# A new issue order for layer 0 and the join, and masked products ahead of state products in the output step

## What was changed

The lists of all four engines are given anew for layer 0 and the join; only the PE list's ends are shown. The steps are the same ones. In outputs0 the masked products (own) of the four blocks of a bank are now all issued first, and then all state products (terms). Before, a block took its own and its terms together, in turning order. The start and stop flags now stand at the first and the last product of the whole bank instead of at those of each block.

```diff
@@ -101,48 +101,48 @@
 ORDER = {
     "PE": """
-        h04 h06 h05 h03 h01 h02 h07 h00 h24 h25 h21 h26 h22 h20 h27 b00 h23 a00 a02 v04 g020 b02 v05 g000 q00 v00 h12 h14 h13 h15 h16 h17 h11 h10 g100 a10 q01
-        b01 a01 v03 S0000 b10 T001 v01 b11 q02 v02 S0010 l42 T000 l41 T011 S0110 m10 g010 q10 K000 a12 b12 a11 K011 T010 S0100 T020 K001 v13 v10 K010 K020 q12
...
-        R501 O510 Jb0 O511 J01 J00 R510 n01 J11 J10 J20 R511 H25 H27 J21 H23 J30 H22 J31 J40 J41 H21 J51 J50 J60 J61 H20 H04 J70 J71 H26 H24 H00 H02 H06 H03
-        H07 H05 H01 H17 H15 H14 H10 H16 H13 H11 H12
...
+        h22 h26 h25 h20 h00 h27 h02 h21 h23 h04 h24 h07 h03 h05 h01 h06 a02 v05 b00 v00 v04 a00 q00 g020 b02 h15 h14 h16 h13 h12 h17 h10 h11 g100 b10 q01 b01
...
+        Ja0 R501 Jb1 Jb0 n00 J01 J00 J10 R511 J11 R510 J20 J21 H23 J31 H25 J30 J41 J40 J50 J51 H20 J60 H01 H24 H26 H07 H00 J61 J70 J71 H22 H03 H06 H27 H21 H04
+        H02 H05 H17 H16 H13 H15 H12 H10 H11 H14
...
@@ -712,6 +712,7 @@
                     pe.wait_ge(*d_s0.at(("S", p, q, d, s)))
                     pe.wait_ge(*g_s.at(("K", p, q, d)))
                 g, vc = values0(p, s)
+                sums = []
                 for j in range(4):
                     b = q * 4 + j
                     out = bank[:, j * 128:(j + 1) * 128]
@@ -723,9 +724,13 @@
                         elif b in n:
                             terms.append((Sn2[d][hr, n.index(b), :], qt[d][q][hr, j * 128:(j + 1) * 128]))
                     own = [(v0[g % 2][:, b, vc:vc + 128], PT[d][q][s][:, j * 128:(j + 1) * 128]) for d in range(2)]
-                    turn = own + terms if j % 2 == 0 else terms + own
-                    for t, (st, r) in enumerate(turn):
-                        mm = eng.matmul(out, lhsT=st, rhs=r, start=t == 0, stop=t == len(turn) - 1)
+                    sums.append((out, own, terms))
+                for out, own, terms in sums:
+                    for t, (st, r) in enumerate(own):
+                        mm = eng.matmul(out, lhsT=st, rhs=r, start=t == 0 and out is sums[0][0], stop=False)
+                for out, own, terms in sums:
+                    for t, (st, r) in enumerate(terms):
+                        mm = eng.matmul(out, lhsT=st, rhs=r, start=False, stop=t == len(terms) - 1 and out is sums[3][0])
                 mm.then_inc(*p_o0.up(e))
 
             def statistics0(e):
```

More of the change, by code:

```diff
@@ L103 @@
     "PE": """
-        h04 h06 h05 h03 h01 h02 h07 h00 h24 h25 h21 h26 h22 h20 h27 b00 h23 a00 a02 v04 g020 b02 v05 g000 q00 v00 h12 h14 h13 h15 h16 h17 h11 h10 g100 a10 q01
-        b01 a01 v03 S0000 b10 T001 v01 b11 q02 v02 S0010 l42 T000 l41 T011 S0110 m10 g010 q10 K000 a12 b12 a11 K011 T010 S0100 T020 K001 v13 v10 K010 K020 q12
-        g110 O000 q11 S0210 S0200 T021 l40 O010 g120 b21 K021 T100 R010 a21 K100 v14 T111 O020 m11 T110 a20 S1100 S1110 v15 R000 S1000 q22 K110 b20 a22 b22
-        K111 T101 g200 q21 S1210 K101 S1010 T120 S1200 m12 q20 O110 b31 T121 v12 K120 K121 T211 v11 O100 S2110 g210 g220 S2100 a30 T210 a31 T201 R110 T200
@@ L108 @@
[L108 to L111, removed]
@@ L112 @@
-        k51 R420 O400 m04 O410 O411 O401 S5201 R411 g511 T521 T520 g521 S5200 g510 K520 K521 S5210 g500 S5001 T500 g520 S5211 g501 R421 T501 S5110 m05 O520
-        O521 S5111 S5011 T511 R520 K500 R400 n10 R521 n11 n00 T510 S5000 K511 K501 J81 J80 S5010 S5101 K510 J90 J91 O500 R410 R401 S5100 Ja1 O501 Ja0 R500 Jb1
-        R501 O510 Jb0 O511 J01 J00 R510 n01 J11 J10 J20 R511 H25 H27 J21 H23 J30 H22 J31 J40 J41 H21 J51 J50 J60 J61 H20 H04 J70 J71 H26 H24 H00 H02 H06 H03
-        H07 H05 H01 H17 H15 H14 H10 H16 H13 H11 H12
+        h22 h26 h25 h20 h00 h27 h02 h21 h23 h04 h24 h07 h03 h05 h01 h06 a02 v05 b00 v00 v04 a00 q00 g020 b02 h15 h14 h16 h13 h12 h17 h10 h11 g100 b10 q01 b01
@@ new lines @@
+        a01 v01 q02 l42 l40 T000 a10 b11 g000 T001 v03 S0010 m10 v10 v02 g110 l41 T011 S0000 b12 S0110 g010 K001 T021 K011 a11 q11 T010 K000 a12 K010 S0100
+        q10 K021 q12 S0210 S0200 m11 T020 O000 O010 a21 R000 a20 R010 K020 q21 b21 v15 S1100 T111 S1110 T100 S1000 O020 v11 g120 a22 T101 K111 b22 b20 T110
+        g200 T120 K100 K110 S1210 v14 v13 R020 S1010 S1200 K120 g210 T121 K101 q22 q20 O110 v12 O100 K121 m12 g220 a31 T211 T210 b31 a30 S2110 S2000 T200 v21
+        O120 S2100 R110 K200 K210 T201 v20 K211 R100 g320 b30 v25 S2010 T220 a32 K201 b32 T221 S2210 q30 m13 K220 R120 y40 K221 S2200 O210 O200 q31 g410 q32
@@ new lines @@
+        g300 S3000 g310 T300 z41 v24 O220 v23 k40 T311 S3110 R210 z40 S3010 R200 K311 T301 k41 q40 S3100 T310 y42 g420 K300 v22 S3200 g400 K310 T321 K301 y41
+        q42 z42 T320 R220 K321 k42 O310 q41 S3210 K320 O300 v34 T400 v35 y50 S4001 O320 v30 z50 k50 v31 S4111 T411 S4000 y52 g421 S4110 K400 S4010 v32 T421
+        S4011 k52 K411 T420 K421 z52 v33 T401 z51 R300 S4210 q50 S4211 K420 R320 y51 S4201 T410 q52 K401 g401 R310 S4200 K410 q51 S4101 S4100 O421 g411 g521
+        O420 O411 g511 T520 S5200 O410 S5201 O401 k51 m04 R420 R411 K520 S5210 T521 O400 g500 S5211 g510 g520 K521 T511 g501 S5001 S5110 S5111 O521 O520 R421
@@ L116 @@
+        m05 R521 S5010 T501 S5100 R410 K511 S5000 R520 n11 T500 n10 R401 T510 K500 S5101 K501 S5011 n01 K510 J81 R400 J80 J91 O500 J90 R500 O501 Ja1 O511 O510
+        Ja0 R501 Jb1 Jb0 n00 J01 J00 J10 R511 J11 R510 J20 J21 H23 J31 H25 J30 J41 J40 J50 J51 H20 J60 H01 H24 H26 H07 H00 J61 J70 J71 H22 H03 H06 H27 H21 H04
+        H02 H05 H17 H16 H13 H15 H12 H10 H11 H14
     """,
     "ACT": """
-        h06 h04 h02 h00 h24 h20 h22 b00 h26 a00 L001 L000 s5 s7 s6 v04 s4 v05 e1 a02 b02 g000 q00 g020 v00 h12 h14 h16 h10 g100 X000 L020 L021 X001 b01 a01
@@ L119 @@
[L119 to L126, removed]
@@ L127 @@
-        O501 R500 R501 Ya Y9 O510 Yb O511 R510 n01 Y0 R511 Y1 Y2 H22 Y3 Y4 Y5 H20 H04 Y6 H26 H00 Y7 H24 H02 H06 H14 H10 H16 H12
+        h26 h22 h00 h20 h02 h04 h24 h06 a02 v05 L020 v00 s5 s6 s7 s4 e1 a00 b00 v04 q00 g020 b02 h12 h14 h10 h16 L001 L000 L021 g100 b01 q01 X001 L011 X000
+        b10 q02 a01 l42 v01 L101 L010 T000 X011 l40 X021 b11 a10 g000 v03 L100 L111 T001 X020 A00 X010 v10 T011 v02 l41 g110 b12 X100 g010 a11 T010 T021 q11
+        a12 A02 L121 q10 q12 L120 L110 O000 T020 X111 O010 R000 X110 R010 a20 a21 q21 b21 L210 v15 O020 X101 L211 L200 X120 T111 T100 A10 X121 T101 v11 g120
@@ new lines @@
+        a22 T110 b20 b22 T120 g200 X211 v14 A12 R020 v13 X210 L201 q22 q20 g210 T121 O110 L220 O100 L221 X200 X201 v12 g220 T211 a31 T210 b31 a30 L300 T200
+        X220 O120 A20 v21 X221 R110 L311 R100 v20 A22 T201 X300 g320 v25 b30 T220 b32 a32 T221 q30 L301 L321 L320 L310 R120 O200 X301 y40 X311 q31 O210 q32
+        g410 g310 g300 A30 L400 T300 z41 O220 L411 v24 v23 k40 T311 X310 z40 R210 R200 T301 X320 k41 q40 L401 T310 X321 y42 g420 T321 v22 g400 X400 A32 y41
+        L420 z42 k42 q42 T320 R220 q41 O310 L410 X411 O300 X401 y50 T400 v35 v34 L500 X420 L421 v30 O320 v31 k50 z50 T411 X421 A40 y52 g421 v32 T421 X410 A42
@@ L128 @@
+        k52 z52 L520 T420 v33 R300 T401 z51 L521 X520 q50 y51 T410 R320 q52 g401 L501 R310 O421 X521 q51 L511 g411 O411 O420 g521 g511 L510 A52 O401 T520 X501
+        O410 k51 X511 R420 O400 R411 T521 X500 g500 T511 g510 g520 g501 X510 O521 O520 A50 R421 R521 T501 R520 R410 n11 T500 R401 n10 T510 R400 n01 O500 Y8
+        O501 O511 R500 R501 Y9 O510 Ya n00 Yb R511 Y0 R510 Y1 Y2 Y3 H20 Y4 H00 H24 Y5 Y6 H26 H22 Y7 H04 H06 H02 H16 H12 H14 H10
     """,
     "DVE": """
-        h05 h01 h03 h07 h21 h27 h25 h23 X000 c5 c6 c4 c7 X001 h17 h13 h11 h15 M000 X020 M001 S0000 X011 M011 X021 X010 S0010 X101 M020 X100 X111 M010 M021
@@ L131 @@
[L131 to L138, removed]
+        h25 h27 h21 h23 h03 h01 h07 h05 X020 c4 c6 c7 c5 h15 h11 h13 h17 X001 X000 X021 M001 M000 X011 X010 M011 M021 X101 m10 S0010 X100 X111 M020 M010 S0000
@@ new lines @@
+        S0110 K011 K001 K000 K010 K021 S0100 X121 S0200 S0210 M100 m11 X110 M111 O000 O010 M110 X120 K020 S1000 S1100 O020 X210 M101 S1110 K111 M120 M121 X211
+        K100 S1210 K110 S1010 X200 K101 S1200 K120 X201 M211 M210 O110 K121 O100 X220 M200 m12 X221 M201 S2110 S2000 X300 S2100 O120 M220 K200 K210 K211 M221
+        S2010 K201 X311 S2210 K220 K221 m13 S2200 X301 M300 O200 X310 X321 O210 S3000 M311 X320 M301 O220 X400 S3110 S3010 K311 M310 X411 S3100 M320 K300 M321
+        S3200 K310 K301 K321 X420 X401 M400 K320 O310 S3210 O300 S4001 M411 M401 X410 X421 O320 S4111 S4000 M420 M421 S4110 K400 S4011 S4010 K411 K421 M410
@@ new lines @@
+        X520 S4210 S4211 K420 S4201 X521 K401 X500 S4200 K410 S4101 O421 S4100 X501 M520 O411 O420 X511 S5200 X510 M521 S5201 O410 O401 M511 m04 K520 M501
+        S5210 O400 M500 K521 S5211 S5110 S5001 S5111 M510 O521 O520 m05 S5100 S5010 S5000 K511 K501 S5011 K500 S5101 J80 J81 K510 Y8 J91 N8 J90 Y9 O501 Ja1
+        O500 Ja0 Ya O511 O510 N9 Jb1 Jb0 Yb J01 Na J00 Y0 J10 Nb J11 Y1 N0 J20 J21 H23 Y2 H25 J31 N1 J30 Y3 N2 J41 J40 N3 Y4 J50 J51 Y5 J60 N4 H07 H01 J61 Y6
+        N5 J70 J71 Y7 N6 H03 H27 N7 H21 H05 H17 H13 H15 H11
```

(10 more changed lines are left out.)

## What the kernel has to compute

```python
def chunk_gated_linear(q, k, v, log_g, s0):
    ...
    o_intra = jnp.einsum('bntsh,bnshv->bnthv', scores, vc)
    ...
    o_inter = jnp.einsum('bnthk,bnhkv->bnthv', q_dec, s_prev)
    o = (o_intra + o_inter).reshape(b_, t, h, v.shape[-1])
    return o, s_final

def bidir_scan(q, k_pair, v, lg_pair, s0):
    flip = lambda a: a[:, ::-1]
    o_f, s_f = chunk_gated_linear(q, k_pair[0], v, lg_pair[0], s0[:, 0])
    o_b, s_b = chunk_gated_linear(flip(q), flip(k_pair[1]), flip(v), flip(lg_pair[1]), s0[:, 1])
    return o_f + flip(o_b), jnp.stack([s_f, s_b], axis=1)

def reference(...):
    for l in range(DEPTH):
        h_c = rms_norm(x_c, norm_w[l]) * (1.0 + sc_c) + sh_c
        h_l = rms_norm(x_l, norm_w[l]) * (1.0 + sc_l) + sh_l
        if l % 2 == 0:
            out_c, st_a, st_b = even_mixer(h_c, ...)   # HGRN2: 4 heads, state 128x128; GLA: 4 heads, state 64x128
            ...
        else:
            out_c, st_c = odd_mixer(h_c, ...)
            ...
        x_c = x_c + g_c * out_c
        x_l = x_l + g_l * out_l
```

## Baseline

| What | Value |
|---|---|
| Time, median of 3 | 686.96 us |
| Time of the profiled execution | 683.67 us |
| Its span on the slowest core | 682.1 us |
| TensorE matmul (PE) busy | 601.9 us (88%) |
| ScalarE (ACT) busy | 475.1 us (70%) |
| VectorE (DVE) busy | 444.6 us (65%) |
| GpSimd (POOL) busy | 246.2 us (36%) |
| Granted TensorE clock by core | 0.976 to 0.982 |

### Its profile

One profiled execution on the slowest core, in us unless ns is written; L12 is line 12 of the kernel. 1 busy time (PEld: TensorE's weight loads), 2 busy tenths in 40 slices (PEclk: granted clock), 3 DMA queues, 4 the chain that ended last, 5 costly groups with the idle time before them and its releaser, 6 DMA issues.

```text
span 682.1 us, 14136 instructions; the slowest of 8 cores (676.4 to 682.1 us)
## 1 busy us (share of the span) xinstructions
PE 601.9 (88%) x4528; PEld 357.4 (52%) x4528; DVE 444.6 (65%) x777; ACT 475.1 (70%) x839; POOL 246.2 (36%) x302
## 2 busy tenths in 40 slices
PE   0029999989999999999997699999999999998895
PEld 0026566647665765544543456665656656455442
DVE  0304667679889888976785842655647566566876
ACT  2608998989999987764652814767667685667685
POOL 6000318537375655325410003042331423404374
PEclk9999999999999999997998799999999999998998
DMA  8999508740653323527789394221517226235544
GB/s 233 192 169 227 101 1 127 114 94 15 126 104 86 56 63 52 100 48 201 211 252 228 111 151 78 56 48 55 113 36 147 47 55 109 57 100 166 190 168 180
DMA packets 41796, 79.56 MB, mean 117 GB/s; under 512 B 3534, under 2 KB 28778, under 8 KB 38908
## 3 DMA queue, kind: packets, MB, share of 16 engines
q0 software_dynamic: 7408, 40.16, 32.7%
q1 hardware_dynamic: 34316, 38.50, 18.1%
HBM read 90.47 MB, written 22.04 MB: 165 GB/s over the span
## 4 chain that ended last, share of the span: by engine, by line
PE 71%; DMA 10%; DVE 8%; issue 5%; ACT 5%; POOL 1%; DVEq 0%; ACTq 0%; SPq 0%; POOLq 0%
PE P L622 20%; DMA mem<-ada_w 6%; PE P L799 6%; PE S L622 5%; PE O L622 4%; PE P L753 4%; DMA mem<-x 3%; PE Y L622 2%; PE Y L753 2%; PE O L638 2%; PE X L622 2%; PE O L893 2%; PE X L753 2%; PE Y L859 2%; PE S L871 2%
## 5 line engine op out<-in xcount | busy, mean ns | idle before, releaser
L622 PE MATMUL P<-hT,mem 128*128 128x512 bf16 x688 | 162.2, 383 | 3.4 <-ACT mem L1209 2.0
L622 PEld LDWEIGHTS P<-hT,mem 128*128 128x128 bf16 x688 | 66.1, 99 | 77.9 <-issue 10.0
L1910 POOL TENSOR_TENSOR mem<-mem 128x512 bf16<-128x512 f32 x24 | 27.7, 1156 | 138.6 <-ACT mem L1248 132.2
L1807 POOL TENSOR_TENSOR xe<-mem,zero 128x8 f32<-128x8 f32 x36 | 11.8, 334 | 110.0 <-DVE mem L1468 109.7
L1630 DVE TENSOR_TENSOR mem<-P,mem 128x512 bf16<-128x512 f32 x32 | 21.9, 683 | 40.9 <-PE P L622 40.9
L1468 DVE TENSOR_TENSOR_SCAN mem<-consts_sb,mem 128x516 f32<-128x516 f32 x36 | 46.0, 1276 | 3.7
L799 PE MATMUL P<-mem,hT 128*128 128x256 bf16 x384 | 45.3, 273 | 0.2 <-DVE mem L1633 0.2
L799 PEld LDWEIGHTS P<-mem,hT 128*128 128x128 bf16 x384 | 37.5, 98 | 5.3 <-issue 0.5
L1880 POOL TENSOR_TENSOR ogT<-ogT,mem 128x512 bf16<-128x512 bf16 x24 | 30.6, 1282 | 26.4 <-ACT mem L1159 26.2
L1652 DVE TENSOR_TENSOR mem<-S,mem 128x512 bf16<-128x512 f32 x48 | 32.7, 684 | 11.3 <-PE S L871 11.2
L1005 ACT ACTIVATE mem<-mem 128x1024 bf16<-128x1024 f32 x17 | 17.9, 1054 | 30.7 <-DVE mem L1562 29.0
(11 more groups left out here) (394 smaller groups left out, 1531.4 us busy)
## 6 DMA issues: line engine op xcount, KB each, us to landing
mem<-ada_w POOLq DMA_DIRECT2D x12, 1024.0 KB, 13.0
y<-mem SPq DMA_DIRECT2D x14, 512.0 KB, 6.2
mem<-x POOLq DMA_DIRECT2D x3, 2048.0 KB, 18.9
mem<-w_h POOLq DMA_DIRECT2D x6, 1024.0 KB, 10.2
mem<-x SPq DMA_DIRECT2D x12, 512.0 KB, 5.9
mem<-w_h POOLq DMA_DIRECT2D x8, 768.0 KB, 8.7
mem<-w_v POOLq DMA_DIRECT2D x8, 512.0 KB, 8.9
mem<-w_o POOLq DMA_DIRECT2D x4, 1024.0 KB, 12.0
```

The lines of the kernel that those rows point to most:

```text
L622: mm = eng.matmul(bank[:, :], lhsT=W[:, kc, c0:c0 + 128], rhs=hT[:, kc, tok0:tok0 + 512], start=kc == 0, stop=kc == 7)
L1910: eng.tensor_tensor(out=rs1, in0=r1[n % 2], in1=gates(h)[:, p * 512:(p + 1) * 512], op=ALU.mult).then_inc(*g_w.up((h, p)))
```

## A guess before measuring

TensorE was taken to bound layer 0. From 686.96 us, 3.5 us for the output step and 0.5 us for the lists were subtracted, giving about 683.0 us, with a range of 677.5 to 688.5 us.

## Measured

Faster: a run takes 1.7% less time than it did.

The kernel after the change takes 674.12 us (median of 4 runs, 673.63 to 674.5), against 685.86 us for the kernel before, timed beside it (median of 4, 683.92 to 687.06). The ratio is 0.9831, with a 95% interval of 0.9803 to 0.986: 11.7 us faster, where 4 were forecast. Of most kernels some executions run slower, with a lower granted clock on some of the cores, and these are left out of all the times given here.

The account below looks back on a forecast made before the run.

Parts of the forecast that it names:

- The output step gives the surest gain, about 3.5 us.: Output step at layer 0's GLA pairs: fewer height changes save an estimated 0.3 us in each of 12 steps.
- TensorE is busy for 172.4 of 180 us: Layer 0, 100 to 280 us: work taken off TensorE shortens the span almost in full, unless a wait replaces it.
- The lists win 0.5 us.: New lists in layer 0 and join: win some of 10.9 us of TensorE stops, lose some; counted at 0.5 us.
- the stop of 3.8 us: Join: TensorE's first stop, waiting for a block added to x, hangs on a reload that took 12.65 us.
- If the reload is no earlier, three half blocks behind it give back 1.7 us.: Join: H01, H07 and H00 precede J61, leaving three half blocks instead of two behind the data; loses about 1.7 us.
- The stop of 3.4 us in layer 0: Layer 0: one TensorE wait behind the state chain, among the 10.9 us of stops a rearrangement might win.
- The way to a slower kernel: Join: late reload, three half blocks at reduced clock, stops grow some 8 us, about 691 us; chance of slower 0.17.

## Afterwards

### Why the prediction was wrong

The forecast was 683.0 us, in a range of 677.5 to 688.5 us. The kernel takes 674.12 us. The direction was right and the size was not.

The main cause of the measured 11.7 us (some 10.5 us against more executions of the kernel before) is that in the join, the stretch from the output projections of layer 0 into layer 1, the reloads of x, on which the residual additions wait, start about 7 us earlier and meet less traffic. The first one is issued at 335.9 us instead of 342.5 us, in the median of the eight cores, and layer 1's first rotation begins at 382.1 us instead of 393.4 us. It takes two moves in lists other than TensorE's, and both are needed. Put back alone in the new kernel, the late normalization of block 8 on VectorE gives 679.45 us, and the late place of the two 768 KB weight loads on GpSimd gives 681.92 us. That these two moves alone would bring the old lists their gain is not shown: no kernel had the old lists with both.

Point by point:

- "The output step gives the surest gain, about 3.5 us." The step itself did what was said: 1.31 us became 1.00 us at the GLA pairs, and the others stayed at 0.89 us. What failed is that the gain was counted in full on the ground that TensorE is busy for 172.4 of 180 us. With the new product order alone the kernel took 684.48 us against 684.78 us, a ratio of 0.9996: nothing. TensorE arrived at the join earlier and then waited for the same late data, a stop of 4.0 us instead of 3.8 us on one core; there 1.56 us of lead had already shrunk to 0.26 us before the join, since the same gate rows ran at a slower clock (3.78 us instead of 2.50 us). With the join repaired, the same edit is worth 3.3 us (677.42 us without it, 674.12 us with it). The term was about right for the kernel after and zero for the kernel before. Its working also left something out: the new step ends on 64 rows, and the change back to 128 rows costs the products behind it 0.1 us (1.83 us instead of 1.73 us). In the old list nine of the twelve steps have 128 rows behind them, which makes an estimated 2.7 us in place of 3.5 us.
- "The lists win 0.5 us." This is the step that failed most. With the new lists and the old product order the kernel takes 677.42 us against 684.40 us, a ratio of 0.9895, some 7 us. The forecast looked at the TensorE list alone and asked what new waits it makes. It named the reload that took 12.65 us as what the stop of 3.8 us hangs on, and did not ask what had made that reload late. The rows for that were in the trace of before: the normalization of block 8 ended at 341.82 us and the first reload was issued at 341.90 us, and a 768 KB weight load was issued at 353.64 us, in the middle of the reloads. The change moves both. The normalization came last there by only some 0.4 us, as the store of block 8 landed at about 341.4 us, so moving it alone was worth little: with the new products and four early normalizations in the old lists the kernel took 685.78 us.
- "If the reload is no earlier, three half blocks behind it give back 1.7 us." The condition did not hold: the first reload was 6.6 us earlier, and the one that had taken 12.65 us was issued 7.7 us earlier on core 7 and took 10.3 us. VectorE's largest stop for x fell from 7.06 us to 0.67 us there. The new list of VectorE also normalizes block 3 ahead of that stop and no longer behind it; what this is worth alone was not tried.
- The stop of 3.4 us in layer 0 (1.5 to 3.4 us over the cores) did go, on all cores, as the forecast allowed. What it brings alone was not tried: the new layer 0 lists were not run with the old lists of the join and of GpSimd. That the output projections began at much the same time (315.7 us instead of 316.6 us in the median of the cores) says little, as fewer layer 0 steps are left behind that point in the new list.
- The way to a slower kernel, late reloads with a slow clock behind them, is a real mechanism. It was in the kernel before already. From 380 to 400 us TensorE's granted clock was 0.74 there and 1.00 after the change on core 7, and the first 16 products of layer 1 went from 5.80 us (core 7) to 3.61 us (core 1).

The parts do not add up, and this belongs to the explanation. Taking one part out of the new kernel costs 6.1 us (join order), 5.3 us (the one normalization, a part of it), 7.8 us (weight loads) or 3.3 us (products), over 17 us without the one counted twice, for a gain of 11.7 us. Adding parts to the old lists gave nothing clear: a ratio of 0.9996 with the products, 1.0017 with four early normalizations as well, 0.9987 with the second weight load moved up to the first too. The first reload starts when the last of two things is done, the normalization and the landing of the first store. Making one of them early leaves the other in charge, and a late reload then takes most of what was saved ahead of it.

### What to carry to other kernels

Where the last wait of a stage is a transfer, look for what its issue waits for, on every engine, before asking what the busiest engine does while it waits; a small step on an engine with time to spare may be what holds the transfer. Time saved ahead of a join counts only if the join's own data come earlier too, so the saving of a faster step should be followed to the next place where its engine waits for something that it did not speed up. Large loads that are needed later belong ahead of, not among, the small transfers that a chain of work hangs on. When several conditions start one transfer, test each by putting it back in the good kernel, since adding it alone to the bad one can show nothing, as here.

### What was not expected of the hardware

Around 310 to 320 us TensorE's granted clock was reduced in all nine kernels on cores 0, 3, 5 and 7, although TensorE was busy. From 310 to 315 us it was 0.50 to 0.91 of full speed. The windows of core 7 (PE busy, PEld, DVE, ACT, POOL, then granted clock, DMA share, GB/s), in the kernel before:

```profile
310.00:320.00 10.00, 9.10 (x46) 3.93 (x46) 7.63 (x17) 5.24 (x10) 6.50 (x6) 0.66 0.65 185
```

and after:

```profile
310.00:320.00 10.00, 10.00 (x55) 4.43 (x52) 3.89 (x10) 2.74 (x5) 5.92 (x7) 0.57 0.95 205
```

What TensorE did around the fall were narrow products: the gate rows in f32 over 6 partitions, key rows, statistics and key-value products. That these make the clock fall was not tried.

A change of height between neighbouring products cost about 0.1 us: a step of 16 took 1.31 us with four changes, 1.00 us with one, and 0.89 us with none, and eight products of an output projection took 1.83 us behind 64 rows and 1.73 us behind 128.

A 512 KB store landed 6.6 us after its issue in the kernel after, and 10.3 and 10.8 us after it in the two kernels in which a 768 KB load had been issued 1 to 2 us ahead of it, all on core 7.
